# Modulation units of a hybrid diffusion step: from two column groups of 512 columns to four of 256

**Profile.** How to read it: one execution, slowest core, us unless ns; L and a number is a source line. 1 busy time by engine, 2 the same in 40 slices (tenths; PEclk the granted TensorE clock), 3 DMA queues, 4 the chain that set the end, 5 groups by cost and what they waited for, 6 DMA issues and landing times.

```text
span 434.8 us, 7419 instructions; the slowest of 8 cores (425.9 to 434.8 us)
## 1 busy us (share of the span) xinstructions
PE 394.5 (91%) x2852; PEld 360.0 (83%) x2852; DVE 295.0 (68%) x522; ACT 217.5 (50%) x387; POOL 128.1 (29%) x164
## 2 busy tenths in 40 slices
PE   0566999999999999898799998979999999999993
PEld 0214576688899999898799997969999999999992
DVE  0486551322247749898888489879989988867763
ACT  4416152322246553655566636576566665665530
POOL 0000023000020019999800002633654454422210
PEclk9995999999999999999999999989999999999998
DMA  7999789976967829654341899675887888868001
GB/s 182 332 266 308 232 317 295 301 275 229 289 246 230 266 75 319 197 172 164 125 151 44 245 344 340 233 284 203 264 285 264 264 265 253 250 220 304 5 2 60
DMA packets 32131, 98.95 MB, mean 228 GB/s; under 512 B 4576, under 2 KB 8800, under 8 KB 32096
## 3 DMA queue, kind: packets, MB, share of 16 engines
q1 hardware_dynamic: 30944, 96.64, 68.3%
q10 hardware_dynamic: 1152, 1.84, 1.3%
HBM read 97.68 MB, written 0.79 MB: 226 GB/s over the span
## 4 chain that ended last, share of the span: by engine, by line
PE 74%; DVE 12%; DMA 6%; ACT 4%; issue 2%; SPq 0%; DVEq 0%; ACTq 0%
PE ps L418 25%; PE ps L467 14%; PE ps L419 10%; PE ps L436 5%; PE ps L529 5%; DVE w_lo L1039 4%; DMA w_raw<-weights_dram 4%; PE ps L544 3%; PE ps L646 3%; DMA x<-xT_dram 2%; PE ps L530 2%; PE ps L545 2%; PE ps L453 2%; ACT w_hi L785 1%; PE ps L444 1%
## 5 line engine op out<-in xcount | busy, mean ns | idle before, releaser
L1039 DVE TENSOR_TENSOR w_lo<-w_raw,w_hi 128x1024 fp32r<-128x1024 f32 x85 | 105.6, 1249 | 29.1 <-ACT w_hi L785 28.8
L785 ACT ACTIVATE w_hi<-w_raw 128x1024 fp32r<-128x1024 f32 x85 | 88.1, 1054 | 31.8 <-PE ps L419 16.6
L418 PE MATMUL ps<-h_hi_lo,w_hi 128*128 128x320 f32 x352 | 92.4, 350 | 2.7 <-DVE h_hi_lo L1369 2.7
L419 PE MATMUL ps<-h_hi_lo,w_lo 128*128 128x160 f32 x352 | 83.6, 238 | 0.0
L418 PEld LDWEIGHTS ps<-h_hi_lo,w_hi 128*128 128x128 f32 x352 | 66.8, 190 | 3.8 <-issue 3.5
L419 PEld LDWEIGHTS ps<-h_hi_lo,w_lo 128*128 128x128 f32 x352 | 68.1, 193 | 0.0
L529 PE MATMUL ps<-x_mixers_hi_lo,w_hi 128*128 128x320 f32 x224 | 61.2, 353 | 0.0
L467 PE MATMUL ps<-x_hi_lo,w_hi 128*128 128x352 f32 x256 | 54.8, 337 | 3.0 <-DVE x_hi_lo L1066 3.0
L530 PE MATMUL ps<-x_mixers_hi_lo,w_lo 128*128 128x160 f32 x224 | 53.6, 239 | 0.0
L467 PEld LDWEIGHTS ps<-x_hi_lo,w_hi 128*128 128x128 f32 x256 | 43.9, 195 | 7.8 <-issue 7.0
L418 PE MATMUL ps<-hidden_hi_lo,w_hi 128*128 128x320 f32 x176 | 46.2, 348 | 0.0
(11 more groups left out here) (187 smaller groups left out, 674.7 us busy)
## 6 DMA issues: line engine op xcount, KB each, us to landing
w_raw<-weights_dram SPq DMA_DIRECT2D x137, 512.0 KB, 5.8
w_raw_late<-weights_dram SPq DMA_DIRECT2D x35, 512.0 KB, 5.1
x<-xT_dram SPq DMA_DIRECT2D x4, 832.0 KB, 11.1
bias<-rpb_dram ACTq DMA_DIRECT2D x8, 224.0 KB, 3.7
x_own<-xT_dram SPq DMA_DIRECT2D x1, 640.0 KB, 4.9
yT_dram<-x_normed SPq DMA_DIRECT2D x4, 160.0 KB, 2.1
past_k<-past_kT_dram SPq DMA_DIRECT2D x1, 512.0 KB, 9.2
v<-past_v_dram SPq DMA_DIRECT2D x2, 128.0 KB, 6.4
```

The source lines that it names most:

```text
L418: mm(out[:, 0:2 * NO], wh, rows[:, 0:2 * NO], start=first, stop=False)
L419: return mm(out[:, 0:NO], wl, rows[:, 0:NO], start=False, stop=last)
L785: nc.scalar.activation(hi[:, slot(u), :], raw_of(u), ACT.Copy).then_inc(hi_ready, 1)
L1039: nc.vector.tensor_tensor(lo[:, slot(u), :], raw_of(u), hi[:, slot(u), :].bitcast(F32), ALU.subtract).then_inc(lo_ready, 1)
```

**Timings so far.**

| | us |
|---|---|
| runs | 438.49, 435.44, 435.90 |
| median | 435.9 |
| the profiled execution | 436.74 |
| its span on the slowest core (core 0) | 434.8 |
| spans of the other cores | 425.9 to 434.2 |

**Computes.**

```python
def _modulation(cond, w_mod, b_mod):
    m = jax.nn.silu(cond) @ w_mod + b_mod
    return jnp.split(m[:, None, :], N_MOD, axis=-1)
...
shift1, scale1, gate1, shift2, scale2, gate2 = mod
h = _rmsnorm(x, norm1_g) * (1 + scale1) + shift1
u = h @ w_in
...
x = x + gate1 * (merged @ w_out)
h2 = _rmsnorm(x, norm2_g) * (1 + scale2) + shift2
```

**Change tried.** Each unit's two blocks are split into halves of 256 columns, and the four pieces go to the four column groups: block x, half h to group 2x + h. Each group now sums four units, and the chunk's result takes 256 columns of its bank in place of 512. So the copy has 256 columns, two transposes are left of four, and the sum over groups becomes two reduces, one for each half of the columns, over two groups each. Loads of weights, their order and all waits stay.

```diff
-        mod_rows = sb("mod_rows", [P, 512])
+        mod_rows = sb("mod_rows", [P, 2 * P])
...
                     for x in range(2):
-                        k = 2 * r + x
-
-                        at = GROUP * (k % GROUPS)
-                        m = mm(ps[at:at + GROUP, bank_of("mod", q), :], stack[:, k, :], raw_of(u)[:, 512 * x:512 * (x + 1)],
-                               start=(k < GROUPS), stop=(k >= KD - GROUPS), tile_position=(0, at))
+                        for half in range(2):
+                            at = GROUP * (2 * x + half)
+                            w = slice(512 * x + 256 * half, 512 * x + 256 * (half + 1))
+                            m = mm(ps[at:at + GROUP, bank_of("mod", q), 0:2 * P], stack[:, 2 * r + x, :], raw_of(u)[:, w],
+                                   start=(r == 0), stop=(r == 3), tile_position=(0, at))
                     m.then_inc(unit_done, 1)
...
-                    for n in range(4):
+                    for n in range(2):
                         m = nc.tensor.transpose(ps[:, bank_of("mod", q), tile(n)], mod_rows[:, tile(n)], ident[:, :])
...
-                    nc.scalar.activation(mod_rows[:, :], ps[:, bank_of("mod", q), :], ACT.Copy).then_inc(mod_copied, 1)
+                    nc.scalar.activation(mod_rows[:, :], ps[:, bank_of("mod", q), 0:2 * P], ACT.Copy).then_inc(mod_copied, 1)
...
-                    turned_ = ps[:, bank_of("mod", q), :].rearrange("p (t a n) -> p t n a", a=GROUPS, n=GROUP)[:, :, 0:2, :]
-                    nc.vector.tensor_reduce(m, turned_, AX, ALU.add).then_inc(mod_read, 1)
+                    turned_ = ps[:, bank_of("mod", q), 0:2 * P].rearrange("p (t x h n) -> p h t n x", x=2, h=2, n=GROUP)
+                    for half in range(2):
+                        done_ = nc.vector.tensor_reduce(mod[:, first + 2 * half:first + 2 * half + 2, :], turned_[:, half, :, 0:2, :], AX, ALU.add)
+                    done_.then_inc(mod_read, 1)
```

**After the run.** The kernel now needs 1.0% less time.

The changed kernel took 432.2 us (median of four runs, 431.95 to 432.41) beside 436.8 us of the kernel before in the same series: ratio 0.990, 95% interval 0.986 to 0.994. Two later series gave 0.9925 (0.9898 to 0.9952) and 0.9921 (0.9898 to 0.9944). So it is faster by 0.8 to 1.0%, some 3.5 to 4.5 us; the forecast was 433.0, 0.7% less.

A forecast was written before the change was run, and what follows sets the result against it. TensorE was taken to bound the chain, level with weight loads from 59 to 83 us. Terms 0.6 + 0.5 + 1.84 gave 2.9 us less: 433.0 us against the 435.9 median (chance 0.63), range 430.2 to 436.2.

The forecast's parts named there:

- The shape of the matmuls: Modulation units: four at a stretch still 1.92 us, a lone unit 0.43 shorter, rounds of 0.22, added weight loads hidden.
- the third rival: Chunks 2 to 10: each 256-column round shows its weight load, 7.9 us, so 440.9 us; chance 0.05.
- Term (a): Chunk 1, ahead of the first k and v products: modulation ready 1.35 us earlier, 0.6 taken as v weights come late.
- The second rival: Shorter lone units make the clock fall earlier, one more half-clock stretch of 3.5 us costing 1.75: 434.7 us; chance 0.14.
- Term (b): From 45 to 83 us: at most 1.9 us from turns and late units, 0.5 taken because of waits for weights.
- the two turns ahead of 59 us: Shorter transpose turns in the 45 to 59 us stage, where DMA has room; the 0.5 us taken of 1.9.
- The first rival: Everything passes: buffers let go sooner bring loads forward and v weights come early; 5.4 us, 430.5 us; chance 0.18.
- Term (c): After the last wait for weights: lone unit 0.43, five turns 1.09, chunk 11's turn 0.22, its unit 1 0.1; sum 1.84.
- the turn of chunk 11: Transposes of chunk 11, at 297.27 us on the chain: 0.22 us less.
- Unit 1 of chunk 11: Runs alone at 281.58 us; some 0.1 of its 0.43 us is left, as ScalarE's last square ends later.
- The sum: Whole kernel: 0.6 + 0.5 + 1.84 = 2.9 us less, 433.0 us against the median of 435.9.

The follow-up runs named there:

- the delay at 77 us: Changed kernel with twelve fp32 matmuls of 128 columns, which nothing reads, ahead of chunk 7's units; 433.2 us, 0.9932 of the kernel before.
- the delay at 56 us: Changed kernel with twelve fp32 matmuls of 128 columns, which nothing reads, ahead of chunk 4's units; 0.9960 of the kernel before.
- the two experiments: Changed kernel with chunks 1, 11 and two chunk 7 units running matmuls twice (433.1 us, 0.9913); changed kernel with four transposes a turn again (435.2 us, 0.9964).

**Why the prediction held, and which of its steps missed.**

*The shape of the matmuls* held. A chunk at a stretch gains nothing (1.93 us), a lone unit 0.41, and the loads stay hidden at 0.215 us a round: the third rival is out. By the rule that the prediction cites, of the Trainium skill's page "TensorE: Matmul & The Clock Gate", section on packing small matmuls, these loads should have shown; the trace of the changed kernel does not agree with it, for tiles that use all 128 rows and differ in column groups.

*Term (a)* held in the mean, 0.52 against 0.6, and for the reason given: on core 0, where the units release the first product, all 1.4 us pass, and elsewhere the v weights or VectorE's rows take the units' place. Not in the forecast was what comes next: in the following stretch 0.33 of the 0.52 went to the clock, so the step that missed is the sum itself, which put nothing for an earlier fall of the clock.

*The second rival* was right in its first half and wrong in its price. The clock fell earlier (between 25 and 32 us instead of 31 and 37), as units of 0.64 us leave more of the time to waits; with chunk 1's units long again it fell as late as before. It came back about where it had (38 to 43 us, before 38 to 45), so the half clock lasted 4.6 us longer in the mean (11.4 against 6.8), more than the one more stretch of 3.5 us that the rival had. But the rows put the price at 0.3 to 0.4 us, not 1.75; a higher one, as the times have it, is not excluded. The rule of the Trainium skill that the prediction cites for this (same page, on oscillation of the clock: bursts between waits for DMA put the array back to half clock) agrees with the granted 0.64 and 0.50 in the stages from 26 to 41 us; the single waits of 0.68 and 0.75 us near 64 and 79 us on core 0 left it at 1.00.

*Term (b)* held: 0.74 measured as the mean of the cores, 0.5 taken, and for the reason given, the two turns ahead of 59 us (0.56). Behind 59 us the other 0.18 lies within the scatter of the cores; that a gain there counts only in part is borne out by the delay at 77 us, of which 1.05 to 1.4 of 2.7 us came through. My own reading of it after the result, that the stage swallows what enters it, was wrong: the delay at 56 us passed almost whole. The first rival, that everything passes, is out by its own sign: on core 0 the wait for weights near 80 us is still there (0.75 us).

*Term (c)* held to the q product: 1.61 measured, 1.52 in the forecast (the lone unit 0.43, five turns 1.09), and the two experiments put 0.43 on the unit and 1.27 on the turns. Of its last two pieces, the turn of chunk 11 came out. On the chain of core 0 it is, beside the 0.44 of the earlier trace rows:

```profile
292.80 0.22 PE ps L445 x2
```

From the matmul behind it to PE's last one it is 131.2 us on every core, before and after, so these 0.22 pass. That the whole stretch from the q product to the end shows no gain (+0.13) is the scatter of the clock's falls and of the exponentials in it. Unit 1 of chunk 11 was put at 0.1 and is worth nothing: from it to the first up product a core takes 5.46 us before and after. So term (c) is 1.83, where 1.84 was forecast.

*The sum*, 2.9: the three terms measured 0.52, 0.74 and 1.83, less the 0.33 of the clock are 2.8, and the mean span of the cores fell by 2.6 and 3.3 us in the two later series. The measured time, that of the slowest core, fell by somewhat more, 3.5 to 4.5, with intervals that begin near 2. Cores start up to 3 us apart (the first unit of chunk 0 between 21.1 and 24.0 us in the three executions), and which of them ends last differs from run to run. That 433.0 came so near 432.2 is in part luck: it was worked out from 435.9, the median of three runs, and the median of the series that it was compared in was 436.8.

**What to carry to other kernels.**

In this kernel a packing that fills all column groups paid only for work that runs alone; where two pieces already run side by side, count the rounds and expect nothing, and look for the gain in what the packing does to the steps behind (here two transposes of four, worth more than the matmuls). In a stage that waits for weights, ask where a shift enters: here, where the loads wait for buffers that the shifted work lets go, it passed almost whole, and just ahead of the last wait half of it was taken up. Where PE waits and a run of products follows, read the granted clock behind the wait: matmuls that nothing reads, put into it, gave the changed kernel 1.3 to 1.5 us by the time, within intervals that overlap, and the kernel before nothing that shows.

**What the runs showed of the chip that was not expected.**

After the wait of 2.65 us ahead of the first up product the granted clock fell to 0.5 (1.2 GHz) for 3.4 or 6.8 us on all 24 cores of three executions of the changed kernel; against a clock that stayed up, the long fall cost 1.1 to 1.5 us, the short one 0 to 0.5. With two units of 1.93 us in place of 1.07 ahead of the wait it fell on one core of eight, with eleven matmuls in the wait on none of 16. And matmuls of 256 columns in four column groups, each with a weight load of 0.110 us, ran at 0.215 us a round with no load showing.
